# Output projection: second and third 512 columns by seven block products instead of eight, with the work around them reordered

## The edit

The four latent tiles and the column blocks 1 and 2 are taken as 2x2 blocks of (tile pair) x (inner half), and the weights as 2x2 blocks of (inner half) x (column block): B11, B21 for block 1 and B12, B22 for block 2. Seven products of such blocks take the place of eight. Four sums of tokens (SX, SY, in three rewrites) and four of weights (in place, in the buffers) are formed by VectorE, results that enter more than one output are added by VectorE or copied by ScalarE, with the still unused last column quarter of the residual buffer as scratch; that quarter of `x` is loaded later. The context tile stays with its four plain products. The weights have four buffers in place of three, the piece of block 2's first half is loaded where the expert's second piece was, and the expert's pieces 0, 1 and 2 are all loaded once blocks 1 and 2 are done and the late steps have been read. The late steps' positions change; `columns`, `shifts` and the turning of tokens stand further back: ten turned blocks lie in tile 2 of the last column block, five in tile 3, none in tile 1.

```diff
-        w_out_ring = [work[:, 4096 * b:4096 * b + 4096].rearrange("p (k n) -> p k n", k=8) for b in (2, 4, 5)]
+        B21, B12, B22, B11 = [work[:, 4096 * b:4096 * b + 4096].rearrange("p (k n) -> p k n", k=8) for b in (2, 3, 4, 5)]
+        w_of = {0: (B21, B22), 3: (B12, B11)}
+        token_sums = [work[:, 4096 * 6 + 2048 * i:4096 * 6 + 2048 * (i + 1)].rearrange("p (k t) -> p k t", k=8) for i in range(2)]
+        SX, SY = token_sums
         x1 = hT_[:, :].rearrange("p (t d) -> p t d", t=TT)
+        PAIR_END = 3 * BANK
+        first_sum = [x1[:, i, PAIR_END:D] for i in range(2)]
+        second_sum = [x1[:, 2 + i, PAIR_END:D] for i in range(2)]
+        mix_quarter = [mixT_[:, a * TOK:(a + 4) * TOK].rearrange("p (k t) -> p k t", t=TOK) for a in (0, 4, 8, HEADS + 1)]
+        near_rows, far_rows = slice(0, 2 * P), slice(2 * P, 4 * P)
+        PAIR = [(1, 0), (1, 1), (1, 4), (2, 4), (2, 2), (2, 3), (2, 0), (2, 1), (1, 2), (1, 3)]
...
-            w_out(1)
+            w_out(B22, 0, 1, s_wout[1])
             late_bias(4)
             sp.wait_ge(s_biasm, HEADS)
-            w_out(2)
+            w_out(B11, 1, 0, s_wout[2])
             sp.wait_ge(s_prod, LATE_HEADS + 8)
-            sp.dma_start(x1, t["x"].rearrange("(t p) d -> p t d", p=P)).then_inc(s_xre, 16)
-            piece(0, 1, 1)
+            sp.dma_start(x1[:, :, 0:PAIR_END], t["x"][:, 0:PAIR_END].rearrange("(t p) d -> p t d", p=P)).then_inc(s_xre, 16)
+            w_out(B12, 2, 0, s_b12)
             sp.wait_ge(s_pv, 5 * HEADS)
             sp.wait_ge(s_o, 5 * HEADS)
             for x in range(2):
                 sp.wait_ge(s_kvout[x], 16 * (HEADS // 2))
             gates(0)
             gates(1)
-            piece(0, 2, 2)
-            w_out(3)
-            w_out(4)
+            sp.wait_ge(s_wdone, WDONE + 1)
+            w_out(B21, 1, 1, s_wout[0])
+            sp.wait_ge(s_omm, START + 5)
+            w_out(B22, 2, 1, s_wout[1])
             gates(2)
-            w_out(5)
             sp.wait_ge(s_late_out, 192)
             sp.dma_start(w_r.rearrange("p (b i) e -> p b (i e)", i=NEAR),
                          t["w_router"].rearrange("(b p i) e -> p b (i e)", p=P, i=NEAR)).then_inc(s_n2load, 16)
             for x, src in enumerate((t["norm2"], mod_d[1:2, 4 * D:5 * D], mod_d[0:1, 4 * D:5 * D],
                                      mod_d[1:2, 3 * D:4 * D], mod_d[0:1, 3 * D:4 * D])):
                 sp.dma_start(channel_rows[4 * x:4 * x + 4, :], src.rearrange("o (b m) -> (o b) m", b=4)).then_inc(s_n2load, 16)
-            w_out(6)
+            sp.wait_ge(s_omm, START + 11)
+            w_out(B12, 3, 0, s_wout[2])
+            sp.wait_ge(s_pair, PAIRED + 7)
+            sp.wait_ge(s_summed, SUMMED + 10)
+            w_out(B11, 3, 1, s_wout[0])
             gates(3)
-            w_out(7)
+            sp.dma_start(x1[:, :, PAIR_END:D], t["x"][:, PAIR_END:D].rearrange("(t p) d -> p t d", p=P)).then_inc(s_xre, 16)
 
             sp.wait_ge(s_omm, START + 15)
-            piece(0, 0, 0)
+            sp.wait_ge(s_prod, LATE_ALL - 1)
+            for r in range(3):
+                piece(0, r, r)
...
+            def copied(i, dst, n):
+
+                act.wait_ge(s_pair, PAIRED + n + i)
+                act.activation(dst[i], bank(i), ACT.Copy).then_inc(s_copied, 1)
...
-            for n in range(1, 3):
-                w_out_landed(2 * n)
-                for tt in range(TT):
-                    pe.wait_ge(s_x1, START + 5 * n + tt - 4)
-                    last = out_tile(n, tt, range(0, 8))
-                    if n == 1 and tt == 0:
-                        late_sums(4, 7)
-                last.then_inc(s_wdone, 1)
-                w_out_landed(2 * n + 1)
-                for tt in range(TT):
-                    last = out_tile(n, tt, range(8, MIX_T))
-                    last.then_inc(s_omm, 1)
-                    if (n, tt) in ((1, 3), (2, 0)):
-                        late_sums(4 + n, 7)
-                    if n == 2 and tt == 1:
-                        columns_turned()
-                    if n == 2 and tt == 4:
-                        shifts_summed()
+            def out_product(dst, tokens, weights, opens):
+
+                for k in range(8):
+                    last = pe.matmul(dst, tokens(k), weights[:, k, :], start=(opens and k == 0), stop=(k == 7),
+                                     skip_group_check=True)
+                return last
+
+            def mixed(half, tt):
+                return lambda k: mix_at(8 * half + k)[:, tt * P:(tt + 1) * P]
+
+            def summed_tokens(table, i):
+                return lambda k: table[:, k, i * P:(i + 1) * P]
+
+            w_out_landed(2, 1)
+            for i in range(2):
+                pe.wait_ge(s_x1, START + i + 1)
+                out_product(bank(i), mixed(0, i), B11, True).then_inc(s_pair, 1)
+                if i == 0:
+                    late_sums(4, 7)
+            pe.wait_ge(s_b12, B12_AT + 16)
+            out_product(bank(5), mixed(0, 4), B12, True)
+            pe.wait_ge(s_x1, START + 5)
+            out_product(bank(4), mixed(0, 4), B11, True).then_inc(s_pair, 1)
+            w_out_landed(0, 2)
+            for i in range(2):
+                pe.wait_ge(s_copied, COPIED + i + 1)
+                out_product(bank(i), mixed(1, i), B21, False).then_inc(s_omm, 1)
+                if i == 0:
+                    late_sums(5, 7)
+            out_product(bank(4), mixed(1, 4), B21, False).then_inc(s_omm, 1)
+            w_out_landed(1, 2)
+            out_product(bank(5), mixed(1, 4), B22, False).then_inc(s_omm, 1)
+            pe.wait_ge(s_summed, SUMMED + 4)
+            for i in range(2):
+                pe.wait_ge(s_x1, START + 6 + i)
+                out_product(bank(i), summed_tokens(SX, i), B11, True).then_inc(s_pair, 1)
+            pe.wait_ge(s_summed, SUMMED + 5)
+            for i in range(2):
+                out_product(bank(2 + i), summed_tokens(SY, i), B12, True).then_inc(s_omm, 1)
+            pe.wait_ge(s_summed, SUMMED + 7)
+            for i in range(2):
+                pe.wait_ge(s_x1, START + 8 + i)
+                out_product(bank(4 + i), summed_tokens(SX, i), B11, True).then_inc(s_pair, 1)
+            pe.wait_ge(s_summed, SUMMED + 9)
+            for i in range(2):
+                pe.wait_ge(s_copied, COPIED + 3 + i)
+                out_product(bank(i), summed_tokens(SY, i), B22, False).then_inc(s_omm, 1)
+                if i == 0:
+                    late_sums(6, 7)
+                    pe.wait_ge(s_read, READ + 2)
+                    columns_turned()
+            pe.wait_ge(s_summed, SUMMED + 10)
+            for i in range(2):
+                pe.wait_ge(s_x1, START + 10 + i)
+                out_product(bank(2 + i), mixed(1, 2 + i), B21, False).then_inc(s_omm, 1)
 
             def last_tile(tt, ks):
                 if 0 in ks:
-                    pe.wait_ge(s_x1, START + 15 + tt - 4)
+                    pe.wait_ge(s_x1, START + min(12 + tt, 15))
                 last = out_tile(3, tt, ks)
                 if MIX_T - 1 in ks:
                     last.then_inc(s_omm, 1)
 
-            w_out_landed(6)
-            w_out_landed(7)
+            w_out_landed(2, 2)
+            w_out_landed(0, 3)
             last_tile(0, range(16))
-            for tt in range(1, 4):
-                for s in range(5):
-                    i = 5 * (tt - 1) + s
-                    last_tile(tt, range(3 * s, 3 * s + 3))
-                    if i == 0:
-                        pe.wait_ge(s_x1, START + 15)
-                        late_sums(7, 4)
-                    turned_block(i)
-                    if i:
-                        logged_block(i - 1)
-                    if (tt, s) in ((2, 1), (3, 0), (3, 3)):
-                        logits({(2, 1): 0, (3, 0): 1, (3, 3): 2}[tt, s])
-                        spread({(2, 1): 0, (3, 0): 1, (3, 3): 2}[tt, s])
-                    if (tt, s) == (3, 1):
-                        latents_turned((0, 1))
-                last_tile(tt, range(15, 16))
+            last_tile(1, range(0, 8))
+            shifts_summed()
+            last_tile(1, range(8, 14))
+            pe.wait_ge(s_x1, START + 15)
+            late_sums(7, 4)
+            last_tile(1, range(14, 16))
+            for i in range(10):
+                last_tile(2, range(8 * i // 5, 8 * (i + 1) // 5))
+                turned_block(i)
+                if i:
+                    logged_block(i - 1)
+                if i == 6:
+                    logits(0)
+                    spread(0)
+            for s in range(5):
+                last_tile(3, range(3 * s, 3 * s + 3))
+                turned_block(10 + s)
+                logged_block(9 + s)
+                if s in (0, 3):
+                    logits(1 if s == 0 else 2)
+                    spread(1 if s == 0 else 2)
+                if s == 1:
+                    latents_turned((0, 1))
+            last_tile(3, range(15, 16))
             pe.wait_ge(s_late_row, LATE_PAIRS)
...
```

(157 more changed lines are left out.)

## What the kernel has to compute

```python
def latent_layer(x, mod, k_ctx, v_ctx, h0, p):
    sh1, sc1, g1, sh2, sc2, g2 = mod          # linear maps of silu(c): silu(c) @ w_ada + b_ada
    ...
    x = x + g1 * (jnp.concatenate([attn, ssm], axis=-1) @ p['w_out'])   # (512, 2048) @ (2048, 2048)
    h = modulate(rmsnorm(x, p['norm2']), sh2, sc2)
    x = x + g2 * expert_choice_ffn(h, p)      # 16 experts; each takes 64 latent and 16 context tokens
    return x
# context_layer does the same for the 128 context tokens, with its own modulation
```

## Baseline

| | us |
|---|---|
| median of 3 runs | 2279.88 |
| lowest and highest | 2278.04 and 2283.81 |
| profiled execution | 2281.81 |
| its span | 2280.0 |

### One profiled run, no edit

How to read it: one execution, slowest core, us unless ns; L and a number is a source line. 1 busy time by engine, 2 the same in 40 slices (tenths; PEclk the granted TensorE clock), 3 DMA queues, 4 the chain that set the end, 5 groups by cost and what they waited for, 6 DMA issues and landing times.

```text
span 2280.0 us, 59423 instructions
## 1 busy us (share of the span) xinstructions
PE 2160.0 (95%) x25462; PEld 1481.9 (65%) x25462; DVE 843.9 (37%) x2018; ACT 545.1 (24%) x1486; POOL 645.7 (28%) x682
## 2 busy tenths in 40 slices
PE   5999999999999999999998699999999899999998
PEld 3458888777776777644444676667667666666663
DVE  4125442366767767646547111111111111111101
ACT  3001111145454555434436200000000000000000
POOL 0244774155555554447733200000000000000000
PEclk9999999999999999999999899999999999999999
DMA  9942231244444453786732999999999999999996
GB/s 371 386 106 57 58 96 61 77 145 145 138 135 141 135 149 116 252 307 208 246 122 99 360 362 414 415 415 414 415 414 414 414 416 416 405 404 410 405 411 249
DMA packets 184211, 610.11 MB, mean 268 GB/s; under 512 B 16670, under 2 KB 93176, under 8 KB 156172
## 3 DMA queue, kind: packets, MB, share of 16 engines
q1 hardware_dynamic: 151672, 552.52, 62.6%
q10 hardware_dynamic: 30644, 43.31, 6.0%
q0 software_dynamic: 1632, 10.49, 2.3%
HBM read 587.07 MB, written 19.20 MB: 266 GB/s over the span
## 4 chain that ended last, share of the span: by engine, by line
PE 78%; DMA 15%; DVE 2%; issue 2%; SPq 1%; ACTq 1%; ACT 1%; POOL 0%; POOLq 0%; DVEq 0%
PE PS L2023 18%; PE PS L1673 14%; PE PS L1815 12%; PE PS L2037 10%; DMA work<-in_w_gate 9%; PE PS L1495 8%; DMA hT_<-in_w_gate 4%; PE PS L1437 3%; PE PS L1372 2%; PE PS L1667 2%; PE PS L1399 1%; DMA mixT_<-in_w_gate 1%; DMA work<-in_w_ada 1%; PE PS L1638 1%; PE PS L2063 1%
## 5 line engine op out<-in xcount | busy, mean ns | idle before, releaser
L2023 PEld LDWEIGHTS PS<-hT_,work 128*64 128x64 f32 x11904 | 425.8, 140 | 113.5 <-issue 75.5
L2023 PE MATMUL PS<-hT_,work 128*64 128x80 f32 x11904 | 442.5, 235 | 44.6 <-issue 19.2
L2856 POOL TENSOR_TENSOR work<-work 128x512 f32<-128x512 f32 x240 | 321.9, 1341 | 283.5 <-ACT work L1129 273.4
L1815 PE MATMUL PS<-work,mixT_ 128*128 128x512 f32 x640 | 282.3, 595 | 0.0
L2932 POOL DMA_INDIRECT out_y<-mixT_,work x15 | 21.5, 1434 | 811.3 <-DVE mixT_ L2732 811.3
L1348 ACT ACTIVATE hT_<-PS 128x480 f32<-128x480 f32 x16 | 9.1, 571 | 891.0 <-PE PS L2023 891.0
L1673 PE MATMUL PS<-hT_,work 128*128 128x320 f32 x768 | 221.4, 435 | 0.0
L1495 PE MATMUL PS<-work,hT_ 128*128 128x256 f32 x960 | 212.8, 380 | 0.7 <-DMA work<-in_w_in 0.7
L1815 PEld LDWEIGHTS PS<-work,mixT_ 128*128 128x128 f32 x640 | 118.8, 190 | 141.9 <-issue 141.6
L1129 ACT ACTIVATE work<-work,cT 128x512 f32<-128x512 f32 x256 | 174.7, 716 | 125.2 <-DMA work<-in_w_ada 64.5
L1495 PEld LDWEIGHTS PS<-work,hT_ 128*128 128x128 f32 x960 | 180.3, 190 | 26.4 <-DMA work<-in_w_in 1.3
(11 more groups left out here) (350 smaller groups left out, 2443.5 us busy)
## 6 DMA issues: line engine op xcount, KB each, us to landing
work<-in_w_gate SPq DMA_DIRECT2D x47, 2048.0 KB, 22.4
work<-in_w_up SPq DMA_DIRECT2D x46, 2048.0 KB, 27.6
work<-in_w_down SPq DMA_DIRECT2D x45, 2048.0 KB, 27.9
work<-in_w_in SPq DMA_DIRECT2D x80, 512.0 KB, 5.1
work<-in_w_ada SPq DMA_DIRECT2D x147, 256.0 KB, 2.8
work<-in_w_ada SPq DMA_DIRECT2D x16, 2048.0 KB, 17.2
work<-in_w_ada ACTq DMA_DIRECT2D x109, 256.0 KB, 3.3
mixT_<-in_w_up SPq DMA_DIRECT2D x10, 2048.0 KB, 27.9
```

What stands on the lines that cost most here:

```text
L1815: last = pe.matmul(bank(tt), mix_at(k)[:, tt * P:(tt + 1) * P], w_out_ring[(2 * n + k // 8) % 3][:, k % 8, :], start=(k == 0), stop=(k == ...
L2023: last = pe.matmul(hidden_at(u, f)[64 * h:64 * h + 64, :], w[:, k % 4, f // 2, f % 2, 64 * h:64 * h + 64], xsT[s][:, k, :], start=opens, s ...
L2856: TT_(acc_ctx[p % 3], acc_ctx[p % 3], prod[i % 2], ALU.add).then_inc(s_padd, 1)
```

## Timing with the edit

Run time stayed within half a per cent, up by 0.38%.

| | before | after |
|---|---|---|
| median of 18 runs each, us | 2281.37 | 2290.02 |
| lowest to highest, us | 2277.98 to 2284.96 | 2284.42 to 2295.46 |
| ratio, 95% interval | | 1.0038 (1.0029 to 1.0046) |
| profiled execution, us | 2281.81 | 2291.05 |
| its span, us | 2280.0 | 2289.2 |

The change made the kernel slower by 0.38%, 8.65 us between the medians. In the profile after, L1963 are the block products, L1854 the other output tiles, L1799 and L1800 the late sums (TensorE's sums over the late steps' results, which give the modulation rows), L1904 the sum of the shifts, L2688 VectorE's sums, L3001 GpSimd's late steps, L1275 ScalarE's eviction of a turned block (its copy out of the PSUM bank), L2565 and L2567 the gain.

The account below looks back on a forecast made before the run. TensorE was taken to bound the kernel where the change acts, its matmuls back to back at full clock. The sum was 2279.9 - 13.8 + 3.5 = 2269.6 us, stated as 2269.5, range 2264.5 to 2277.5.

Parts of the forecast that it names:

- 16 products fewer save 13.8 us: Blocks 1 and 2 on TensorE: 160 products fall to 144, each two records of 0.431 us, taking 13.8 us off the path.
- VectorE has room for 41 us more work: VectorE, busy 74.5 of 130 us there, takes at most 36 us of sums plus 5 us of eight small adds.
- the stream keeps up with some 15 us to spare, less the sums: Late stream: step 224 stood at 1106 us; TensorE wants the result behind step 228 at about 1125 us.
- 3 to 4 us of waits in all: Waits expected for VectorE's sums and for the first gains of block 1, 3 to 4 us together.
- Behind the projection the gain carries through: Experts' stretch: its end hangs on its stream's start; pieces 3 to 5, issued at 1243.6 us, move with TensorE.
- pieces 0 to 2 land in idle time: Expert's pieces 0 to 2 still land in the transfers' idle time ahead of the last tile's end; no cost given.
- The denser turning costs about 1 us: Turning of tokens packed denser in tile 2: may cost about 1 us.
- The other side: VectorE's program holds back the stream, with about 2287 us: VectorE's 41 us more work delays the late stream; five sums each stall TensorE 3 to 4 us; slower: chance 0.08.

## Afterwards

### Why the prediction was wrong

Forecast were 2269.5 us, 10.4 us below the time before; measured were 2290.02 us, 8.65 us above the time before in the same series. **The main cause: the late stream, the 256 steps of modulation work threaded through VectorE, ScalarE and GpSimd, ended some 12 us later, and the last late sums (TensorE's sums over the steps' results), the turning of the finished tokens and everything behind them wait for it.** Counted from the start of column block 1, the last late sums began at 169.7 us in place of 158.3. With the late steps from 181 on cut to 64 of 512 columns and nothing else changed, the kernel took 2266.78 us, 13.8 us below the kernel before.

Point by point:

- *16 products fewer save 13.8 us.* Right where they are done: blocks 1 and 2 took 129.6 us in place of 141.8, with 1.5 us of new waits.
- *VectorE has room for 41 us more work, and the stream keeps up with some 15 us to spare, less the sums; 3 to 4 us of waits in all.* This step failed. The work itself was not set too low: the sums cover 24,576 columns by the code and took 30.3 us, where the forecast had 26,600 columns and at most 36 us (2,048 columns too many, the size of four of the small adds that it adds on again). The room in busy time was there too (102.17 of 130 us), but VectorE's program is in order, and a late step that stands behind a sum waits for it. By the forecast's own figures 36 us of sums overdraw 15 us to spare; that they would vanish in VectorE's idle time was not argued. With the later sums cut to an eighth or a quarter the kernel took 2280.25 us, so the part of the sums that this run leaves out cost 9.8 us. The forecast also looked at the wrong place. The slack was taken at step 228 and the block products; the stream's end was not looked at, where the kernel before had 1.2 us of slack (1168.05 against 1169.29 us). TensorE had its sum of the shifts and its last late sums further back in its program now, but the stream ended 12.4 us later, and TensorE stood 6.49 us for the one and 5.57 us for the other.
- *Why the stream came later.* The sums are the larger part: with the later ones cut to an eighth or a quarter the last late sums began 6.7 us earlier. That VectorE's time is what is dear shows in the run with the same sums cut into pieces of 512 columns: they took 11.8 us more of it, and the kernel 12.8 us more (2302.84 us), although GpSimd's longest step fell from 5.53 to 2.25 us; part of this was lost inside the blocks, where TensorE then stood for the sums. Even with small sums the last late sums began 4.7 us later than before. That part arises between late steps 224 and 240, 42.4 us apart in that run and 27.8 before: five gains and four adds stand there in place of one gain, and VectorE and ScalarE stand 2.65 and 6.80 us for a block product and its gain. It was read from the trace and not isolated by a run, and neither was the load of the last quarter of `x`, beside which one of the last late pieces took 8.70 us to land.
- *Behind the projection the gain carries through, and pieces 0 to 2 land in idle time.* The first half fits: the expert's pieces 3 to 5 were issued 6.0 us later, counted from block 1, and the kernel ended 5.3 us later. The second half failed. The transfers had idle time, but not at that moment. Pieces 0 to 2 were issued 6 us ahead of the store of the last late rows, which then took 5.80 us in place of 1.65, and the first turned block waits for that store before it leaves its bank. With the pieces issued behind the store the kernel took 2284.76 us, 0.19% above the kernel before in place of 0.38%.
- *The denser turning costs about 1 us.* This came out: from the first eviction to the last turned block the kernel took 62.3 us in place of 72.4, 10.2 us less, where the 26 matmuls that are no longer in it are worth 11.2 us. To pack it denser still bought little: with a further tile of products moved ahead of the late sums the stretch took 60.7 us, its start came 2.7 us later, and the time was 2287.31 us, at a ratio of 1.0037 to the kernel before where the changed kernel had 1.0038.
- *The other side: VectorE's program holds back the stream, with about 2287 us.* A slower kernel was given a chance of 0.08. The first half of this path, the stream held back by VectorE, came out, and its direction and size did; that the size fits is partly luck, as the second half did not come out: it had each of five sums stall TensorE by 3 to 4 us. The block products stood 1.5 us in all; the stalls came behind them.

The sum of it, from the two traces and from the start of block 1: 12.2 us gained in the blocks; then the late sums 11.4 us and the first eviction 16.1 us later than before; 10.2 us back in the shorter stretch behind it; 5.9 us lost at the last turned block. The 3.9 us ahead of block 1 in that pair are scatter, as far as the traces show: a second trace of the kernel before began there at 1009.2 us, five variants of the changed kernel at 1007.3 to 1011.8 us. From block 1 to the end the pair differs by 5.3 us where the medians differ by 8.65; a single pair of traces does not account for the other 3 us.

### What to carry to other kernels

When work is added to an engine that also drives a side stream in program order, follow the stream to its last step and read the slack at the place that consumes it; free time in the busy shares does not show it. A consumer that had 1.2 us of slack becomes the new limit as soon as the stream comes later by more than that. Large transfers with no urgency of their own belong behind a small store that somebody waits for, not just ahead of it; moving them was worth some 4 us here.

### What the runs showed of the hardware

- A VectorE sum of two operands in SBUF and a GpSimd step that reads SBUF hold each other up for whole instructions: GpSimd's step took 5.34 us beside a sum of 5.38 us and 1.28 us without; a 512-column piece of a sum took 1.75 us against GpSimd's steps and 0.68 us without. The Trainium skill says in "SBUF — State Buffer", section "Who interferes with whom", that a VectorE instruction with two SBUF inputs contends with a GpSimd instruction that reads SBUF, and that the order of issue decides who is blocked. The traces agree: the step of 5.34 us began at 1057.00 us, behind the sum that had begun at 1055.82 us. Cutting a long instruction did not remove the contention here, it moved it to the engine that mattered more.
- After TensorE had stood 6.49 us for the sum of the shifts and, after 7.3 us of products, 5.57 us for the late stream, its late sums took 1.06 us each in place of 0.62, and six matmuls of the next tile 3.99 us in place of 2.74. The granted clock from 1184 to 1191 us was 0.65, a mix of the full level of 2.4 GHz and the lower one of 1.2 GHz. The full clock had been granted from 1130 to 1165 us. By these times the second wait cost an estimated 2 us beyond its own length.
